# Two weight units of the first pass in a borrowed buffer, norm squares added by pairs, and a reordered opening

## The edit

Four things change. In the first pass the up units 5 and 6 (`EXTRA`, pairs 10 to 13) no longer use the ring: they are cast into the x buffer that tile 3 gets later, are stored from there at pair 6, and the load of x of tile 3 comes at pair 14 instead of ahead of the pass. The squares of the first norm of tiles 3 to 8, of the second norm of tiles 2 to 8 and of blocks 0 to 5 of the third norm go in float32 to the `acc` buffers of the pairs, GpSimd adds them two by two into bf16, and the norm's matmuls are four, four and five instead of eight. In the opening the squares and the first norm of tile 2 come after tile 1's layer norm and among its output projection; the halo's layer norm follows; the four convolution builds come among the gated linear units instead of ahead of and between them; the constants are loaded after the first cast. The LN statistics on VectorE are issued in groups.

```diff
+EXTRA = (U_UP + 5, U_UP + 6)
...
 def unit_el(u):
...
     p += [("sq1", 0, range(8)), ("st1", 0), ("r1", 0), ("y1", 0, range(8))]
-    p += [("sq1", 1, range(8)), ("st1", 1), ("r1", 1), ("y1", 1, range(8)), ("cw", 1, 0), ("cw", 1, 1)]
+    p += [("sq1", 1, range(8)), ("st1", 1), ("r1", 1), ("y1", 1, range(8))]
     for c in (0, 2):
...
             p += [("V", m, c), ("V", m, c + 1), ("glu", m, c), ("glu", m, c + 1)]
-        p += [("cw", 1, 2), ("cw", 1, 3)] if c == 0 else []
+            p += [("cw", 1, 0), ("cw", 1, 1)] if (c, m) == (0, 1) else [("cw", 1, 2 + m)] if c == 2 else []
     p += [("ain", 1)]
...
           ("B", 1, 3), ("vb", 1, 3), ("gel", 0, (0,), ()), ("gel", 1, range(4), ())]
-    p += [("bn", 0, 0), ("bn", 1, 0), ("bn", 1, 1), ("bn", 1, 2), ("bn", 1, 3), ("rstd", 0), ("rstd", 1)]
+    p += [("bn", 0, (0,)), ("bn", 1, range(4)), ("rstd", 0), ("rstd", 1)]
     p += [("wsm", 0), ("vln", 0), ("vln", 1)]
...
     p += [("S", m, c) for m in both for c in range(4)] + [("mb", m, c) for m in both for c in range(4)]
-    p += [("sq1", 2, range(8)), ("st1", 2), ("r1", 2)] if nt >= 2 else []
     p += [("ylc", 1, range(4)), ("ME", 1), ("lna", 1), ("ylc", 0, range(4)), ("ME", 0), ("ra", 1)]
-    p += [("lnb", 1, range(4)), ("sil", 1), ("lna", 0), ("ra", 0), ("lnb", 0, range(4)), ("sil", 0)]
-    p += [("hcp", 2), ("y1", 2, range(8))] if nt >= 2 else []
-    for m in (1, 0):
-        for k in range(KD):
-            p += [("O", m, k), ("xa", m, k)]
+    p += [("lnb", 1, range(4)), ("sil", 1)]
+    p += [("sq1", 2, range(8))] if nt >= 2 else []
+    for k in range(4):
+        p += [("O", 1, k), ("xa", 1, k)]
+    p += [("st1", 2)] if nt >= 2 else []
+    p += [("lna", 0), ("ra", 0), ("lnb", 0, range(4))]
+    p += [("r1", 2), ("hcp", 2), ("y1", 2, range(8))] if nt >= 2 else []
+    p += [("sil", 0)]
+    for k in range(4, KD):
+        p += [("O", 1, k), ("xa", 1, k)]
+    for k in range(KD):
+        p += [("O", 0, k), ("xa", 0, k)]
     p += [("sq2", 1), ("st2", 1), ("sq2", 0), ("st2", 0), ("r2", 1), ("r2", 0), ("y2", 1), ("y2", 0)]
-    if nt >= 3:
-        p += [("x", 3)]
     for f in range(1, nt + 1):
...
                 p += [("bh", f, j)]
+            if f == 1:
+                p += {6: [("keepx", 1)], 14: [("x", 3)] if nt >= 3 else []}.get(j, [])
             if f > 1:
...
                     6: [("U", m, 0), ("U", m, 1), ("gel", m, (0, 1), (0, 1))],
-                    7: [("U", m, 2), ("U", m, 3), ("gel", m, (2, 3), (2, 3)), ("bn", m, 0), ("bn", m, 1)],
-                    8: [("bn", m, 2), ("bn", m, 3), ("rstd", m), ("C", m, 0)],
+                    7: [("U", m, 2), ("U", m, 3), ("gel", m, (2, 3), (2, 3)), ("bn", m, (0, 1))],
+                    8: [("bn", m, (2, 3)), ("rstd", m), ("C", m, 0)],
                     9: [("vln", m), ("cev", m, 0), ("C", m, 1), ("cev", m, 1)],
...
         u = unit_of(it)
-        if u is not None and (u < U_CV or it[1] > 1) and (u, max(it[1], 1)) not in uses:
+        if u is not None and (u < U_CV or it[1] > 1) and (u, max(it[1], 1)) not in uses and not (it[1] < 2 and u in EXTRA):
             uses.append((u, max(it[1], 1)))
...
     return banks
...
+def paired(s, m):
...
+    return s == "sq3" or (s == "sq2" and m > 1) or (s == "sq1" and m > 2)
...
+def pair_numbers(plan):
...
+    return {key: n for n, key in enumerate(
+        (it[0], it[1], k // 2) for it in plan if it[0] in ("sq1", "sq2", "sq3") and paired(it[0], it[1])
+        for k in (it[2] if len(it) > 2 else range(KD)) if k % 2 == 0 and (it[0] != "sq3" or k < 6))}
...
-        r1_of = lambda m: ps[:, bank_no[("st1", 0, 0)], 0:HALO] if m == 0 else st_r
+        r1_of = lambda m: ps[:, bank_no[("st1", m, 0)], 0:width1(m)] if m in (0, 2) else st_r
         r2_of = lambda m: ps[:, bank_no[("st2", 0, 0)], 0:4] if m == 0 else st_r
...
                 key = (unit_of(it), max(it[1], 1))
+                if key[0] in EXTRA and key[1] == 1:
+                    if key not in started:
+                        started.add(key)
+                        e.wait_ge(wcx[EXTRA.index(key[0])], 16)
+                    return NSLOT + EXTRA.index(key[0])
                 n = use_no[key]
...
                         e.wait_ge(d_on, 1)
-                    e.wait_ge(ready, n)
-                    o = bank(b0, *((rd, n) if m > 0 else (d_y1, 8) if s == "st1" else (d_yh, 1)))
-                    for k in range(KD):
-                        i = e.matmul(o[:, 0:W], onesm[:], src[:, k, 0:W], start=k == 0, stop=k == KD - 1)
+                    rows = range(KD)
+                    if paired("sq" + s[2], m):
+                        rows = (0, 1, 2, 6, 7) if s == "st3" else range(4)
+                        e.wait_ge(p_sq, pair_no["sq" + s[2], m, 2 if s == "st3" else 3] + 1)
+                    if s == "st3" or not paired("sq" + s[2], m):
+                        e.wait_ge(ready, n)
+                    o = bank(b0, *((d_y1, 8 * m + 8) if s == "st1" and m in (0, 2) else (d_yh, 1) if m == 0 else (rd, n)))
+                    for k in rows:
+                        i = e.matmul(o[:, 0:W], onesm[:], src[:, k, 0:W], start=k == 0, stop=k == rows[-1])
                     i.then_inc(done, 1)
...
+            def square(s, m, k, in_):
...
+                n = pair_no[s, m, k // 2]
+                if k % 2 == 0:
+                    e.wait_ge(p_g, NFC * {"sq1": m - 2, "sq2": m - 1, "sq3": m}[s])
+                    if n >= NSET:
+                        e.wait_ge(p_sq, n - NSET + 1)
+                i = e.activation(out=acc[n % NSET][:, k % 2, :], in_=in_, func=AF.Square)
+                if k % 2 == 1:
+                    i.then_inc(a_qp, 1)
...
             def silu(q):
...
                         e.wait_ge(pe_c, 8)
-                    elif m > 2 and it[2][0] == 0:
-                        e.wait_ge(pe_r2, m - 1)
                     for k in it[2]:
...
                             e.wait_ge(xl[m % NX][k // 4], 16 * (m // NX + 1))
+                        if paired("sq1", m):
+                            square("sq1", m, k, x_of(m)[:, k, :])
+                            continue
                         i = e.activation(out=sq[:, k, 0:width1(m)], in_=x_of(m)[:, k, 0:width1(m)], func=AF.Square)
-                    if it[2][-1] == KD - 1:
+                    if it[2][-1] == KD - 1 and not paired("sq1", m):
                         i.then_inc(a_q1, 1)
...
                         e.wait_ge(cst, 16)
-                    elif m == 2:
-                        e.wait_ge(d_y1, 16)
                     elif m == 3:
...
                         e.wait_ge(pe_c, 8)
-                    elif m == nt:
-                        e.wait_ge(pe_r2, m)
-                    elif m > 1:
-                        e.wait_ge(pe_r1, m + 2)
                     for k in range(KD):
                         e.wait_ge(d_xa, n_o(m, k))
+                        if paired("sq2", m):
+                            square("sq2", m, k, x_of(m)[:, k, :])
+                            continue
                         i = e.activation(out=(sqh if m == 0 else sq)[:, k, 0:no(m)], in_=x_of(m)[:, k, ocols(m)], func=AF.Square)
-                    i.then_inc(a_q2, 1)
+                    if not paired("sq2", m):
+                        i.then_inc(a_q2, 1)
                 elif s == "r2":
                     if m == 1:
-                        e.wait_ge(d_y1, 8 * min(nt, 2) + 8)
+                        e.wait_ge(d_y1, 16)
                     elif 1 < m < nt:
...
                         e.wait_ge(p_g, q - NSET + 1)
+                    if m > 1 and j < NSET:
+                        e.wait_ge(p_sq, pair_no["sq3", m - 1, 2] + 1)
                     e.activation(out=acg[:, 0, :], in_=ps[:, bb, :], func=AF.Identity, bias=vcol(C_CFB + j),
...
                         e.wait_ge(d_xd, 8 * (m - 1) + k + 1)
+                        if k < 6:
+                            square("sq3", m, k, x_of(m)[:, k, :])
+                            continue
                         i = e.activation(out=mx[:, k, :], in_=x_of(m)[:, k, :], func=AF.Square)
...
                 elif s == "bn":
-                    b = it[2]
-                    e.wait_ge(a_gv, n_v(m, b))
-                    mine(e.bn_stats(out=bst[:, b, :], in_=vt_of(m)[:, b, :]))
-                    own_done()
-                    e.bn_aggr(out=(bagh if m == 0 else bag)[:, b, :], in_=bst[:, b, :]).then_inc(d_bag, 1)
-                    e.wait_ge(d_bag, n_v(m, b))
+                    for b in it[2]:
+                        e.wait_ge(a_gv, n_v(m, b))
+                        mine(e.bn_stats(out=bst[:, b, :], in_=vt_of(m)[:, b, :]))
+                    for i, b in enumerate(it[2]):
+                        e.wait_ge(d_own, own[0] - len(it[2]) + 1 + i)
+                        e.bn_aggr(out=(bagh if m == 0 else bag)[:, b, :], in_=bst[:, b, :]).then_inc(d_bag, 1)
+                    e.wait_ge(d_bag, n_v(m, it[2][-1]))
                 elif s == "vln":
...
                 s, m = it[0], it[1]
```

(50 more changed lines are left out.)

## The program it belongs to

```python
y = rms_norm(x, g1)
z = y @ w_in + b_in                      # 2048 columns: value, gate, u, v
A = silu(LN(causal_dwconv31(value * sigmoid(gate))))
B = gelu(u) * (tril(W_s) @ LN(gelu(v)) + b_s)   # per 128 positions, per head
h = x + concat[A, B] @ w_out
y2 = rms_norm(h, g2)
g, v = split(causal_dwconv3(y2 @ w_up))  # 2 x 2816 columns
h = h + (silu(g) * v) @ w_down
out = rms_norm(h, g3)
```

## Baseline

| | |
|---|---|
| measured | 1517.09 us median (1516.34 to 1634.92, 3 runs) |
| profiled execution | 1515.59 us, span of the slowest core 1514.0 us (cores 1507.7 to 1514.0) |
| PE busy | 1423.6 us, 94% of the span |
| DVE, ACT, POOL busy | 896.8, 891.3, 479.2 us |
| chain that ended last | PE 83%, DVE 5%, DMA 5%, ACT 3%, issue 2%, POOL 1% |
| DMA | 295.52 MB, mean 195 GB/s |

### Profiler output for the unedited kernel

One profiled execution on the slowest core, in us unless ns is written; L12 is line 12 of the kernel. 1 busy time (PEld: TensorE's weight loads), 2 busy tenths in 40 slices (PEclk: granted clock), 3 DMA queues, 4 the chain that ended last, 5 costly groups with the idle time before them and its releaser, 6 DMA issues.

```text
span 1514.0 us, 25166 instructions; the slowest of 8 cores (1507.7 to 1514.0 us)
## 1 busy us (share of the span) xinstructions
PE 1423.6 (94%) x8112; PEld 684.1 (45%) x8112; DVE 896.8 (59%) x1738; ACT 891.3 (59%) x1327; POOL 479.2 (32%) x408
## 2 busy tenths in 40 slices
PE   4958977899999999999999999999999999999996
PEld 2524444344554445444454445444454445544442
DVE  4655685454685457655585557754586556744742
ACT  3264544646667467756658366755658366755751
POOL 0000444402463034601353034601344023611750
PEclk9968999999999999999999999999999999999999
DMA  9799879965599966944686547845577546845642
GB/s 197 153 223 242 191 175 249 215 134 169 182 253 250 245 206 227 270 142 154 206 251 206 173 138 251 258 146 170 190 250 216 167 153 218 236 132 167 201 128 75
DMA packets 151136, 295.52 MB, mean 195 GB/s; under 512 B 6496, under 2 KB 47584, under 8 KB 148832
## 3 DMA queue, kind: packets, MB, share of 16 engines
q1 hardware_dynamic: 123792, 251.70, 52.1%
q0 software_dynamic: 17424, 29.36, 13.0%
q10 hardware_dynamic: 9792, 12.86, 3.6%
HBM read 265.31 MB, written 45.09 MB: 205 GB/s over the span
## 4 chain that ended last, share of the span: by engine, by line
PE 83%; DVE 5%; DMA 5%; ACT 3%; issue 2%; POOL 1%; ACTq 0%; DVEq 0%; SPq 0%; POOLq 0%
PE ps L553 35%; PE ps L577 19%; PE ps L481 11%; PE ps L539 7%; PE ps L489 4%; PE ps L460 3%; PE ps L520 2%; DMA kept<-ring 2%; DMA ring<-wup 1%; DVE vb L844 1%; PE ps L527 1%; DMA ring<-wio 1%; DVE acc L952 1%; DMA xb<-xt 1%; ACT sym L610 1%
## 5 line engine op out<-in xcount | busy, mean ns | idle before, releaser
L553 PE MATMUL ps<-sym,ring 128*128 128x512 bf16 x2816 | 634.6, 382 | 22.4 <-DVE uh L957 12.3
L1031 POOL TENSOR_TENSOR acc<-acc,bb 128x511 f32<-128x511 f32 x176 | 223.5, 1270 | 804.0 <-DVE acc L954 803.9
L553 PEld LDWEIGHTS ps<-sym,ring 128*128 128x128 bf16 x2816 | 273.2, 98 | 351.8 <-issue 34.7
L577 PE MATMUL ps<-g,ring 128*128 128x512 bf16 x1408 | 308.6, 379 | 0.7 <-DVE uh L957 0.7
L724 ACT ACTIVATE acc<-ps,vecs_s 128x512 f32<-128x512 f32 x176 | 136.7, 777 | 268.4 <-PE ps L553 254.9
L949 DVE SCALAR_TENSOR_TENSOR acc<-ps,vecs_s,acc 128x510 f32<-128x510 f32 x176 | 131.4, 747 | 209.8 <-ACT bb L726 205.4
L983 POOL TENSOR_TENSOR g<-acc 128x512 bf16<-128x512 f32 x176 | 226.8, 1290 | 0.0
L577 PEld LDWEIGHTS ps<-g,ring 128*128 128x128 bf16 x1408 | 137.7, 98 | 167.0 <-issue 1.6
L481 PE MATMUL ps<-y,ring 128*128 128x512 bf16 x768 | 177.9, 387 | 0.0
L729 ACT ACTIVATE acc<-ps,vecs_s 128x512 f32<-128x512 f32 x176 | 137.2, 780 | 41.1 <-PE ps L553 41.1
L952 DVE SCALAR_TENSOR_TENSOR acc<-ps,vecs_s,acc 128x510 f32<-128x510 f32 x176 | 131.2, 746 | 27.1 <-ACT acc L729 27.0
(11 more groups left out here) (109 smaller groups left out, 1210.5 us busy)
## 6 DMA issues: line engine op xcount, KB each, us to landing
ring<-kept SPq DMA_DIRECT2D x119, 1024.0 KB, 6.2
ring<-kept SPq DMA_DIRECT2D x48, 704.0 KB, 4.5
ring<-kept SPq DMA_DIRECT2D x24, 1152.0 KB, 8.0
kept<-ring SPq DMA_DIRECT2D x17, 1024.0 KB, 15.0
xb<-xt SPq DMA_DIRECT2D x16, 1024.0 KB, 8.9
out<-xb SPq DMA_DIRECT2D x32, 512.0 KB, 2.9
ring<-wup POOLq DMA_DIRECT2D x11, 1024.0 KB, 16.6
ring<-wdn POOLq DMA_DIRECT2D x16, 704.0 KB, 13.0
```

Of the source, the lines that this page charges most:

```text
L553: i = e.matmul(o, sv[:, k, col:col + 128], y[:, k, :], start=k == 0, stop=k == KD - 1)
L577: ins = e.matmul(o, rv[:, c, i * 128:(i + 1) * 128], g[:, 11 * h + c, :], start=h == 0 and c == 0, stop=h == 1 and c == 10)
L1031: e.tensor_tensor(out=ag[:, 1:TT], in0=ag[:, 1:TT], in1=bbuf[q % 2][:, 0:TT - 1], op=ALU.add).then_inc(p_add, 1)
```

## Forecast, written ahead of the run

TensorE was taken to bound the kernel from about 340 us, idling some 70 us before that on transfers and ScalarE and VectorE chains. 16 us early plus 5 us steady made 21 us less: 1496 us, range 1480 to 1509.

## Timing with the edit

About level: a run takes 0.31% less time than it did.

The changed kernel takes 1512.58 us (median) against 1517.07 us of the kernel before: 0.9969 of its time, 95% interval 0.9959 to 0.9978. Measured once more, on the chip of the last experiments, it was 0.996 (0.9945 to 0.9974). It is faster, by a fifth of what was forecast. Some executions of any of these kernels run several per cent longer with a lower granted clock on one die; the ratios leave them out, the medians don't.

A forecast was written before the change was run, and what follows sets the result against it.

The forecast's parts named there:

- 16 in the opening and the first pass: Before about 340 us: transfers, tile 2's squares moved, and later constants with moved builds together give 16 us back.
- 5 in the steady passes: Later passes: fewer norm matmuls, less the waits for GpSimd's adds at the first norm, net 5 us gained.
- 8 to 14 us to two units: First pass, 228 to 304 us: two units fewer in the ring and x of tile 3 loaded later, 8 to 14 us back.
- the rest of the idle time was VectorE's own work: First pass, 228 to 304 us: idle PE time beyond the 8 to 14 us back belongs to VectorE's work.
- a store of 26.71 us in the chain of waits: First pass: VectorE, and with it every pair, stood behind this 26.71 us store of a kept unit.
- 4 to 6 us from moving the squares of tile 2: Ahead of the first pass: 10.2 us leave the chain to the first layer norm, about half returns, 4 to 6 us gained.
- tile 2's eight multiplies: Opening: they stand between the output projection's adds, so about half of the gain from moving tile 2's squares returns.
- the later constants and the moved builds cancel: Opening: later constants free bandwidth for first weights, four conv builds run among the glu evictions; about zero together.
- 11.5 us for 52 matmuls less: Steady passes: second norm loses 4 in 7 tiles, third 3 in 8, 52 matmuls at 0.22 us, 11.5 us saved.
- 1.8 us of wait: First norm in each of six passes: PE waits 1.8 us for GpSimd's four adds, 11 us, against 5 us saved.

The follow-up runs named there:

- the last experiments: Changed kernel with units 5 and 6 back in the ring, 1510.67 us; itself, 1510.06; four stores less, 1507.57; that with half of VectorE's builds, 1505.06.
- three of the variants: Changed kernel with half of VectorE's builds, 1515.67 us; with units 5 and 6 back in the ring, 1513.81 us; without pair sums, 1529.32 us.

## Review

### Why the prediction was wrong

The forecast was 1496 us, 21 us less: 16 in the opening and the first pass, 5 in the steady passes. The time was 1512.58 us against 1517.07. The steady passes came as forecast, 4.9 us on the mean of the cores; the opening and the first pass gave 1.4 us instead of 16.

**The main cause: in the first pass the limits lie side by side, and a wait that is removed uncovers the next.** The forecast gave 8 to 14 us to two units that no longer pass through the ring and to the later load of x. The step that failed was to credit that much of TensorE's idle time from 228 to 304 us on core 4 (9.4 and 6.7 us) to transfers, as if nothing else stood beside them. After the change the idle time there is 6.7 and 9.3 us. On the mean of the eight cores TensorE waits 26.6 us from 127 to 345 us before and 26.7 us after the change; what it waits for has moved, from casts (3.5 us and then none) to VectorE's evictions of the convolution (5.0 and then 11.2 us). The wait of 5.7 us for a cast at pair 10 on core 4 (pairs are counted from 0) was running beside VectorE's convolution builds and evictions, and with the cast on time TensorE waits 8.2 us for VectorE at the same pair, on every core. The wait of 8.0 us behind a store shrank to 2.4 us, but up to pair 14 the pass is 2.5 us longer, and 3.5 of the 5.7 us saved after it are given back in the down part. With the two units put back into the ring and the rest of the change in place, the kernel took 1510.67 us, against 1510.06 us of the changed kernel on the same chip; on the mean of the cores the second pass starts 1.5 us later without the borrowed buffer. So the term of 8 to 14 us is about 1.5 us on the mean and 0.6 us, within the noise, on the slowest core.

That two limits stand beside each other is shown by taking each away. With half of VectorE's convolution builds left out of the kernel before, TensorE's waits for casts rose from 3.5 to 9.1 us on the mean of the cores, and the kernel gained nothing (1.0014 of its time). With the same builds left out of the changed kernel, the pass up to pair 14 shrank by 4.4 us, and GpSimd's waits for stores grew (on one core 2.65 and 4.16 us became 7.78 and 5.69): 0.9973 of before, where the changed kernel took 0.9969, so no gain. With the stores of four ring units left out of the changed kernel, VectorE's waits stayed at 8.2 and 3.0 us; the second pass started 1.6 us earlier and the time was 2.5 us less. With both left out the second pass started 5.7 us earlier and the kernel took 1505.06 us, 5.0 us less than the changed one. The forecast did say that the rest of the idle time was VectorE's own work; it didn't ask how much of the transfer waits VectorE's work covered as well.

**Who stood behind the store.** The forecast said that VectorE, and with it every pair, stood behind a store of 26.71 us in the chain of waits. It was GpSimd, which waits for the store of a slot before it issues the next cast into it; the adds of the pairs stand behind that in its queue, and VectorE's copies, on which PE was seen to wait, came late for that reason. The long wait also belongs to another store: GpSimd stood still 9.24 us for one that let it go on at 252 us, and TensorE 8.0 us in consequence, while the 26.71 us store, landed at 262 us, held GpSimd up by 2.42 us at most. The Trainium skill ("Perfetto Trace Analysis", "Tensor Engine Instruction") says that ScalarE, VectorE and GpSimd take their instructions strictly in order; the timelines here agree, with an add whose input VectorE had finished by 245.5 us and which starts only behind the cast, at 252.99 us. So work given to GpSimd in the first pass sits behind these waits too.

**Ahead of the first pass.** The forecast was 4 to 6 us from moving the squares of tile 2 off the chain to the first layer norm; it was 1.6 us on the mean in these two executions. On the chip of three of the variants it was about 2.9 us: the first up matmul came at 129.2 us with the old opening and at 125.9 to 126.6 us with the new one. The first part was right: on core 4 the layer norm's squares began at 78.18 instead of 88.30 us, and the main run of the output projection at 99.35 instead of 107.99. By the second norm's matmuls 3.7 of these 8.6 us were left (119.76 against 123.46), since tile 2's eight multiplies (110.91 to 116.26 us) now stand ahead of the adds, as forecast; then those eight matmuls took 3.23 us instead of 1.89, at a lower granted clock (0.64 from 119 us on, where it was 1.00), and 2.4 us were left at the first up matmul. That the later constants and the moved builds cancel, as forecast, holds on core 4, where tile 1's u projection ends at 77.5 us in both kernels; on the mean of the cores it ends at 77.3 instead of 76.2 us, so they cost about 1 us.

**The steady passes: right.** The forecast counted 11.5 us for 52 matmuls less in the second and third norm (12.3 by the 1.89 us for eight that it read), and 1.8 us of wait against 0.9 us of saving at each first norm. On core 4 TensorE waits 13.2 us in six such norms for GpSimd's adds: 4.2 in the first pass, 1.7 in each of four others and 2.2 in the last. Passes 2 to 8 fell from 1168.7 to 1163.8 us, and without the pair sums they took 1168.2 us (on six cores). The forecast put the same 1.8 us on the norm in the first pass. There the wait is 2.6 to 4.2 us on the eight cores, and the adds cost more than they save: the first pass's down part takes 64.9 and 65.5 us in two executions of the changed kernel and 63.9 us without the pair sums.

**Left open.** Why the pass up to pair 14 is 2.5 us longer isn't settled piece by piece. Two contributions are in the traces. One is a wait of 1.5 to 3.3 us for a loaded unit near 180 us on three cores; on core 6 that load took 24.9 us to land, and what crowded it isn't shown. The other is matmuls at a lower clock after the longer wait (5.91 us instead of 3.62 for sixteen). Passes 2 to 8 were not taken apart by norm.

### What to carry to other kernels

Before a wait is credited with its length, look at what the other engines do during it: here VectorE was busy 33 of 38 us in the stretch of the cast wait, and removing that wait was worth only the distance to VectorE's end. If two limits lie side by side, take both away in one run before you judge either: here they gave nothing clear one by one and 5.7 us ahead of the second pass together. A wait on an engine's result can be a wait on a transfer that blocks the queue of a third engine, so follow it back to the instruction that sat still. Moving norm sums from TensorE to an idle engine pays where TensorE has other work between the squares and the sum (no wait for the adds shows at the second and third norms), and costs where the sum comes right behind them (1.7 us of wait for 0.9 us of saving).

### What the runs showed of the hardware

The 76 adds gave GpSimd 95 us more work (group of the page of the changed kernel):

```profile
L1086 POOL TENSOR_TENSOR sym<-acc 128x512 bf16<-128x512 f32 x76 | 95.4, 1271 | 229.6 <-ACT acc L635 229.5
```

Whether an add of GpSimd slows VectorE down depended on where VectorE's operands lie. An operation with one operand in PSUM did not slow down: on core 4, 19 of the adds into x (`xb<-xb,ps`, 128x512 f32) ran wholly beside the new adds, at 690 ns each, and 39 ran beside none, also at 690 ns. One without and one beside:

```profile
308.55 0.69 DVE L971 TENSOR_TENSOR xb<-xb,ps 128x512 f32<-128x512 f32 x1 [0.94 <-PE ps L574]
...
314.92 2.51 POOL L1086 TENSOR_TENSOR sym<-acc 128x512 bf16<-128x512 f32 x2
...
315.45 0.69 DVE L971 TENSOR_TENSOR xb<-xb,ps 128x512 f32<-128x512 f32 x1 [0.38 <-PE ps L574]
```

An operation with both inputs in SBUF waited: the tiny product of `uh` and `vecs_s` (128x2) takes 0.16 us with no add beside it, and seven times in the first pass, when it started late in an add of GpSimd, it took 0.36 or 0.37 us and ended 0.01 to 0.03 us after that add.

```profile
213.93 0.16 DVE L823 TENSOR_TENSOR corr<-uh,vecs_s 128x2 f32<-128x2 f32 x1 [0.48 <-ACT uh L782]
...
252.85 1.26 POOL L1034 TENSOR_TENSOR g<-acc 128x512 bf16<-128x512 f32 x1
...
253.77 0.36 DVE L823 TENSOR_TENSOR corr<-uh,vecs_s 128x2 f32<-128x2 f32 x1 [1.44 <-ACT uh L782]
```

The Trainium skill ("GPSIMD Engine Reference", "Key points") says that the two engines share their SBUF interfaces, with contention when VectorE's instruction has two SBUF inputs or runs in a 2-port perf mode. The trace agrees for two SBUF inputs (0.36 us against 0.16); no run here shows the perf mode.
